# One DiT layer on eight cores: four weight and shift operations placed elsewhere in the input projections

**Profiler page.** How to read it: one execution, slowest core, us unless ns; L and a number is a source line. 1 busy time by engine, 2 the same in 40 slices (tenths; PEclk the granted TensorE clock), 3 DMA queues, 4 the chain that set the end, 5 groups by cost and what they waited for, 6 DMA issues and landing times.

```text
span 1747.3 us, 28023 instructions; the slowest of 8 cores (1736.9 to 1747.3 us)
## 1 busy us (share of the span) xinstructions
PE 1579.0 (90%) x9252; PEld 788.6 (45%) x9252; DVE 718.5 (41%) x1134; ACT 570.3 (33%) x946; POOL 420.5 (24%) x238
## 2 busy tenths in 40 slices
PE   0179789698999999998899999999999999999996
PEld 0045334344666666444444444444444444444443
DVE  0057667477233222364233333333333333333226
ACT  1046145233888888104511111111111111111133
POOL 1000025243100010040033133431334214342230
PEclk9999999899999999999999999999999999999998
DMA  7999947484983979553632654446453563536614
GB/s 143 172 257 252 165 74 120 86 122 70 170 146 71 148 138 153 159 83 49 97 49 49 97 74 72 69 78 97 66 80 59 87 97 56 88 51 96 114 35 165
DMA packets 90685, 185.82 MB, mean 106 GB/s; under 512 B 3888, under 2 KB 63024, under 8 KB 86832
## 3 DMA queue, kind: packets, MB, share of 16 engines
q0 software_dynamic: 78640, 142.65, 53.1%
q1 hardware_dynamic: 11904, 41.39, 7.1%
HBM read 318.28 MB, written 8.39 MB: 187 GB/s over the span
## 4 chain that ended last, share of the span: by engine, by line
PE 73%; DMA 12%; DVE 7%; issue 3%; ACT 2%; POOL 1%; DVEq 0%; POOLq 0%; SPq 0%; ACTq 0%
PE psum L283 71%; DMA arena<-w_ada 9%; DVE arena L290 3%; DMA arena<-qkg 2%; DVE arena L638 1%; PE psum L287 1%; DMA arena<-x_own 1%; DMA arena<-w 1%; ACT arena L391 1%; DVE arena L296 1%; POOL arena L290 1%; DVE arena L431 1%; ACT arena L640 0%; DVE arena L981 0%; ACT arena L642 0%
## 5 line engine op out<-in xcount | busy, mean ns | idle before, releaser
L283 PE MATMUL psum<-arena 128*128 128x512 bf16 (+5 forms) x8572 | 1542.4, 348 | 131.1 <-DMA arena<-w_ada 73.5
L283 PEld LDWEIGHTS psum<-arena 128*128 128x128 bf16 (+3 forms) x8572 | 745.1, 99 | 898.7 <-issue 191.1
L290 DVE TENSOR_TENSOR arena<-psum,arena 128x512 f32<-128x512 f32 (+2 forms) x602 | 408.5, 715 | 633.3 <-PE psum L283 590.5
L290 POOL TENSOR_TENSOR arena<-arena 128x2048 bf16<-128x2048 bf16 (+1 forms) x104 | 312.0, 3014 | 355.8 <-DMA arena<-w 247.4
L1084 ACT ACTIVATE arena<-psum 128x512 f32<-128x512 f32 x128 | 75.3, 588 | 656.7 <-PE psum L283 656.7
L841 ACT ACTIVATE arena<-psum 128x768 bf16<-128x768 f32 x288 | 226.5, 810 | 43.8 <-PE psum L283 36.6
L280 POOL DMA_DIRECT2D arena<-w_ada x48 | 36.1, 752 | 392.3 <-PE psum L283 361.6
L290 DVE TENSOR_TENSOR arena<-arena 128x256 f32<-128x256 f32 (+3 forms) x163 | 104.4, 640 | 28.4 <-ACT arena L1151 10.8
L391 ACT ACTIVATE arena<-arena 128x2048 bf16<-128x2048 f32 x26 | 49.6, 1908 | 190.0 <-DVE arena L290 108.1
L280 POOL DMA_DIRECT2D arena<-w x24 | 25.4, 1057 | 296.6 <-PE psum L283 253.1
L1086 ACT ACTIVATE arena<-arena 128x512 bf16<-128x512 f32 x128 | 80.6, 629 | 12.1 <-ACT arena L1084 0.4
(11 more groups left out here) (44 smaller groups left out, 262.4 us busy)
## 6 DMA issues: line engine op xcount, KB each, us to landing
arena<-w_ada POOLq DMA_DIRECT2D x48, 1024.0 KB, 13.9
arena<-w POOLq DMA_DIRECT2D x24, 2048.0 KB, 17.1
arena<-x_own SPq DMA_DIRECT2D x16, 1024.0 KB, 17.0
arena<-w_in POOLq DMA_DIRECT2D x7, 2048.0 KB, 21.8
arena<-w POOLq DMA_DIRECT2D x8, 1536.0 KB, 13.6
arena<-x_oth SPq DMA_DIRECT2D x8, 1024.0 KB, 12.3
out<-arena SPq DMA_DIRECT2D x16, 512.0 KB, 2.8
arena<-w_out POOLq DMA_DIRECT2D x3, 2048.0 KB, 19.0
```

Of the source, the lines that this page charges most:

```text
L283: S.add('pe', lambda e, o_=out, l=lhsT, r=rhs, a=start, b=stop, kw=kw: e.matmul(o_, lhsT=l, rhs=r, start=a, stop=b, **kw), reads=reads, wr ...
L290: S.add(eng, lambda e, o_=out, a=in0, b=in1, op=op: e.tensor_tensor(out=o_, in0=a, in1=b, op=op), reads=reads, writes=writes)
```

**Old kernel.**

| | before |
|---|---|
| median of 3 runs | 1749.67 us (1747.08 to 1976.22) |
| profiled execution, its own time | 1748.87 us |
| its span, slowest core (core 7); all cores | 1747.3 us; 1736.9 to 1747.3 us |
| PE, DVE, ACT, POOL busy | 1579.0, 718.5, 570.3, 420.5 us |
| chain of waits, shares of the span | PE 73%, DMA 12% (w_ada pieces 9%), DVE 7% |
| stretch 206 to 220 us, core 7 | PE busy 0.86 us, DMA at 164 GB/s, granted clock 0.72 |
| stretch 220 to 238 us, core 7 | PE busy 14.70 us, DMA at 64 GB/s, granted clock 0.84 |
| stretch 296 to 319 us, core 7 | PE busy 8.71 us, DMA at 168 GB/s, granted clock 0.76 |
| stretch 319 to 345 us, core 7 | PE busy 25.69 us, DMA at 55 GB/s, granted clock 0.89 |
| PE busy in 206 to 221 and 302 to 322 together, of 35 us | cores 0 to 7: 11.96, 10.28, 8.93, 12.13, 11.25, 8.31, 8.21, 7.25 us |

**Task.**

```python
mod_lat = (silu_c @ w_ada[layer] + b_ada[layer])[:, None, :]        # (B, 1, 6D)
sh1, sc1, gt1, sh2, sc2, gt2 = jnp.split(mod_lat, N_MOD, axis=-1)
...
h = modulate(rmsnorm(x, g1), sh1, sc1)          # h * (1 + scale) + shift
q, k, v, u = split_proj(h @ w_in)               # w_in: 2048 x 3072, columns q 1536 | k 512 | v 512 | u 512
q = apply_axial_rope(rmsnorm(heads(q, N_Q_HEADS), q_g), tabs)
k = apply_axial_rope(rmsnorm(heads(k, N_KV_HEADS), k_g), tabs)
attn = latent_attention(q, k, v, kc, vc)
four = fourier_mix(u, w_f)
x = x + gt1 * (jnp.concatenate([attn, four], axis=-1) @ w_out)
h2 = modulate(rmsnorm(x, g2), sh2, sc2)
x = x + gt2 * sq_relu_mlp(h2, w1, w2)
return rmsnorm(x, final_norm_g)
```

**Modification.** Four things are placed elsewhere; no work is added or removed. The load of the K weights is issued after the first step of `g_sh` in the first U pair, the step that issues the last piece of output 0, instead of ahead of it. The row of the shift and the in-place shifts of tiles 0 to 3 come ahead of the last U projection, those of tiles 4 to 7 stay behind it. The load of the first Q weights is issued at the second K unit instead of the tenth.

```diff
@@ -488,7 +488,6 @@
         v_evac(NT - 1)
-        wslot[3] = load_wb(w_in[:, 3 * 512:4 * 512])
...
@@ -524,12 +523,20 @@
             if c < 3:
                 next(g_sh)
+                if c == 0:
+                    wslot[3] = load_wb(w_in[:, 3 * 512:4 * 512])
                 next(g_sh)
                 for i in FP[c + 1]:
                     fold(i)
             else:
                 for _ in g_sh:
                     pass
+                S.alias('shb', ['ada2'])
+                S.alias('ext', ['ada2'])
+                shift_rows(modcol[:, 0, :, 0:1], 'modcol0')
+                for g0, g1 in ((0, 2), (2, 4)):
+                    for kc in range(16):
+                        shift('act' if kc % 3 == 1 else 'dve', kc, g0, g1)
             bank = project_v(m_)
...
@@ -538,14 +545,10 @@
-        S.alias('shb', ['ada2'])
-        S.alias('ext', ['ada2'])
-        shift_rows(modcol[:, 0, :, 0:1], 'modcol0')
         for i in range(16):
             mm(PS(6), SHB[:, i, :], wbv(wslot[5])[:, i, :], i == 0, i == 15, ['shb', 'wb%d' % wslot[5]], ['ps6'])
-        for g0, g1 in ((0, 2), (2, 4), (4, 8)):
-            for kc in range(16):
-                shift('act' if kc % 3 == 1 else 'dve', kc, g0, g1)
+        for kc in range(16):
+            shift('act' if kc % 3 == 1 else 'dve', kc, 4, 8)
...
@@ -701,7 +704,7 @@
             if t >= 2:
                 next(g4)
-            if t == 9:
+            if t == 1:
                 wslot[0] = load_wb(w_in[:, 0:512])
```

**Predicted.** TensorE was taken to end the time where the change acts, its large holes being waits for w_ada pieces behind 2 MB loads. Terms of 14, 3 and 14 us sum to 31, less a little 30: 1720 us, 8 in 10 between 1709 and 1737.

**Effect.** Faster: a run takes 1.8% less time than it did.

| | before | after |
|---|---|---|
| median, the runs taken side by side | 1748.38 us | 1717.43 us |
| ratio, 95% interval | | 0.9823 [0.9801, 0.9845] |
| slowest core of the profiled execution | 1747.3 us (core 7) | 1716.1 us (core 1); core 7: 1715.8 us |
| PE busy, that core | 1579.0 us (core 7) | 1572.1 us (core 1); core 7: 1575.1 us |

A forecast was written before the change was run, and what follows sets the result against it.

The forecast's parts named there:

- less a little: Whole sum: 31 us on core 7 reduced for transfers that now meet, to 30 us.
- the first hole: U projections, 13.15 us before 220.02: piece lands about 12.7 us earlier; 12.5 us, and about 1.5 us from faster matmuls.
- the wait for the shift row: Before 237.98: the 3.28 us wait goes, as the row's copy runs under the last U projection; 3 us.
- the second hole: K units, 14.60 us before 319.31: two holes of 1.39 us remain, 11.8 us gained, plus 2.6 us: 14 us.
- The matmuls after each hole: After first hole, granted clock 0.84, about 1.5 us gained; after second, slow group 6.60 against 3.96, 2.6 us back.
- What is saved by the K units: Behind K: everything is in order behind TensorE, nothing hangs on absolute time, so the gain is kept.
- The way to slower: Early Q weights precede scale pieces, K weights come late: both 13 us waits return, DVE adds some 5 us: 1755 us.

**Why the prediction was right.**

**The main cause.** The time fell from 1748.38 to 1717.43 us because two 2 MB weight loads no longer stand, in GpSimd's queue and in a stretch in which the DMA is full, ahead of the 1 MB w_ada pieces that TensorE waits for next. TensorE's waits for such pieces between 184 and 345 us of the trace fell from 31.5 to 5.6 us on core 7. With the K weights alone moved, the kernel took 1735.78 against 1748.93 us (ratio 0.9934); with the Q weights alone, 1734.04 us (0.9913); with the shift part alone, 1746.86 us (0.9986). The three reductions add up to 1.67% (1.72% by the medians), against 1.77% for the whole change (0.9823): the parts add up within their intervals. With both loads moved and the shift part put back, the ratio was 0.9839.

**The forecast of 1720 us** was a sum of three terms, less a little: 14 us for the first hole (TensorE's wait of 13.15 us in the U projections for the last w_ada piece of the shift, behind the K weights), 3 us for the wait for the shift row, and 14 us for the second hole (the wait of 14.60 us in the K units for a w_ada piece of the scale, behind the Q weights). On core 7, from the start of the U projections to the first transposes of the K units, which holds the first two terms, 71.8 us became 55.1, 16.7 less (forecast 17); from there to the second Q unit, which holds the third, 82.6 became 65.9, again 16.7 less (forecast 14). That the whole came out so near is in part luck: on this core the third term gave 2.7 us more than forecast, and a later start of the U projections, which was not in the sum, took 2.4 us back.

- *The first hole would close because the piece lands 12.7 us earlier, and the K weights would still come in time.* Right. The piece landed at 205.4 us instead of 219.9, and the K weights at 220.6, with no wait for them at the first K unit. With only half of the K weights loaded in the old place, 1 MB less, the hole shrank by 7.5 us on average over the eight cores (from 13.15 to 3.65 us on core 7, from 12.32 to 5.54 on core 1): it is the bytes in front that make it. By the Trainium skill, page "DMA: Bandwidth & Descriptors", section "Two DMAs through the same engine are not ordered", descriptors within one queue of one DMA engine start in order. The landings agree: the piece behind the K weights landed 6.2 us after them, about the time of its own 1 MB at 164 GB/s (worked out: 6.4).
- *The shift row's wait of 3.28 us would go and bring 3 us.* The wait went; the size is not settled. DVE's chain of shifts still begins when the shift is known, and the first transposes in the K units stand at its end, behind GpSimd: they waited 1.86 us with this part alone. The chain even grew: from the copy for the row to the end of GpSimd's first sum for the transposes it took 19.0 us before (236.13 to 255.08, core 7) and 21.4 after (219.82 to 241.22), with an eviction of the U projection (1.4 us) and one shift of 3.3 us in it. The part brought 2.4 us alone (0.9 to 4.0).
- *The second hole would go because the Q weights move into a stretch where the DMA is half idle; two holes of 1.39 us would be left, 14 us gained.* The mechanism is right, the size was 2.7 us too small: one hole of 2.04 us was left on core 7 (1.16 to 4.14 over the eight cores), for the first piece behind the Q weights, and the later pieces came with no wait above 0.6 us on any core. The forecast let the neighbours' waits of 1.08 and 1.39 us stand and added another; in all, waits of 17.1 us in the K units became 2.04, 15.0 less, where 11.8 were forecast. The reason given, the stretch with room, also counts. With the Q weights issued three units later instead, behind all the scale pieces, the kernel took 1739.63 us against 1744.23 and gained only 0.24%: the hole in the K units went, but the first Q unit waited 9.52 us for its weights. Order alone was enough for the K weights, which TensorE needed late enough. For the Q weights it was not, at the one later place that was tried; what brought the gain was to move them earlier, into the stretch that had 76 GB/s before and 134 after.
- *The matmuls after each hole would run faster.* Right on core 7: before, the mean granted clock was 0.72 and 0.68 in the stretches with the holes, where TensorE stood idle; after, both are at 1.00. The matmul group after the second hole took 6.60 us, its neighbours 3.96, and the groups around the first took 55.5 us together, against 53.93 after: 2.6 and 1.6 us, as forecast. On cores that kept a longer wait part of this stays: on core 1, the slowest after, the group behind a wait of 3.88 us took 6.38.
- *What is saved by the K units is kept to the end.* Right: from the second Q unit to the end 1409.0 us before and 1408.6 after.
- *The way to slower, both waits coming back elsewhere*, did not happen with this change, but it is what the late Q weights showed in part (the wait of 9.52 us).

Open: why the U projections began 2.4 us later on core 7 (a wait of 3.56 us for a piece that lay before the changed loads, against 1.27) was not tried; over the eight cores this wait lies between 0.84 and 3.56 us after and between 1.27 and 3.12 us before.

**What to carry to other kernels.**

Where several loads share one queue that is full, look at what each engine waits for next and issue in that order: a large load that is needed later costs its whole transfer time to the small one behind it. Before moving such a load back, count from its issue to its first use; if the full stretch reaches that far, move it forward, into a stretch where the DMA has room; issued behind, as the late Q weights here, it moves most of the wait instead of taking it away. A short wait that is taken out in front of a chain on another engine is partly given back at that chain's end.

**What the runs showed of the hardware.**

One DVE shift of 256 elements in bf16 takes 0.27 to 0.28 us, but one of those moved ahead took 3341 ns, in the same stretch in which GpSimd ran four tensor_tensor operations (223.79 to 226.57 us). After, core 7: the GpSimd row, then the DVE shifts by themselves from 223 us on (duration min/median/max in ns), then their busy time and count in three stretches:

```profile
223.79 2.78 POOL L630 TENSOR_TENSOR arena<-arena 128x256 f32<-128x256 f32 x4
```

```profile
L431 DVE TENSOR_SCALAR arena<-arena x12: 273/275/3341, 222.7 to 227.9; 128x256 bf16<-128x256 bf16 x12
```

```profile
220.90:223.50 2.60, 2.54 (x13) 1.00 0.98 153
223.50:226.80 3.30, 3.30 (x3) 1.00 1.04 176
226.80:228.40 1.60, 1.60 (x9) 1.00 1.05 164
```

Thirteen shifts in 2.6 us, then almost none for 3.3 us, then nine in 1.6. The Trainium skill, page "SBUF — State Buffer", section "Who interferes with whom", says that a DVE operation in a mode that uses two ports and GpSimd contend for one pair of ports, and that the side that comes second fully blocks. The rows agree as to the blocking; whether the shift runs in such a mode, and whether this is the cause, was not tried. Here the shift was held for about as long as all four GpSimd operations together, and the DVE chain behind the shift row is some 3 us longer by it. It is the same on all eight cores: one shift of 3339 to 3349 ns in each, beside a GpSimd run of 2.77 to 2.79 us. But before, beside a run of four such operations (235.97 us on, 3.81 us), three shifts of 744 to 769 ns came through on core 7. What decides between the two is open.
